# A transformer layer on eight cores: the first norm's transposes as transposing DMAs from SP, with scale and shift in place on DVE

## The chip, the cores and the metric

The kernel runs on the 8 NeuronCores of one Trainium2 chip. Each core computes one prompt sequence of 4096 rows and one short sample sequence of 64 rows; no core exchanges anything with another. The metric is the device time in microseconds of the slowest core, as the median of the runs of one comparison.

## The reference, cut to what matters

```python
def trunk_layer(x, c, pos, past, w):
    sh1, sc1, g1, sh2, sc2, g2 = ada_modulation(c, w['w_ada'], w['b_ada'])
    h = rmsnorm(x, w['norm1_g']) * (1.0 + sc1) + sh1            # the first norm
    z = h @ w['w_in']
    u, v, c_q, c_kv, k_r = jnp.split(z, IN_SPLITS, axis=-1)
    y_a = gmlp_mix(gelu(u), gelu(v), w['w_s'], w['b_s'])
    q = mla_queries(c_q, pos, ...); ckv = rmsnorm(c_kv, ...); krope = rope(rmsnorm(k_r, ...), pos)
    y_b = block-causal attention of q over keys and values made from ckv, krope (8 heads)
    x = x + g1 * (concat(y_a, y_b) @ w['w_out'])
    h2 = rmsnorm(x, w['norm2_g']) * (1.0 + sc2) + sh2
    gate, up = split(h2 @ w['w_ffn_in'])
    x = x + g2 * ((silu(gate) * up) @ w['w_ffn_out'])
    return x, ckv, krope, v
```

D_MODEL is 1024, D_FF 2816. The model dimension has to stand on the partitions before `h @ w_in`, so the normalised rows (128 rows x 1024) must be transposed. The scale `norm1_g * (1 + sc1)` and the shift `sh1` are vectors over the model dimension, so once the rows are transposed they are one scale and one bias per partition.

## The kernel before, in words

The work of a core is cut into blocks. Block 0 is the sample (64 rows); blocks 1 to 8 are 512 prompt rows each, four tiles of 128 rows. An engine's program is written out by hand, in order, as one loop over n = 0 to 9 (n = 9 holds only what is left of the feed-forward part). A block n has these stages:

1. `h @ w_in` for u and v out of the tile HT (L1160, L1169), HT holding the transposed first norm of the block: 8 chunks of [128 x 512] bf16. HT is read again for the latents at L1200 and L1207.
2. "Phase 2": latents, their norms, rope, transposes of queries and keys, in the order of the list P2.
3. "Phase 3": the attention, in K = 16 n units (24 in block 0). A head has U = 2 n units. In unit k PE does the scores of unit k + 2 (L1301), the values of unit k (L1312), and then a share of filler; ACT does the exponential (L1550).
4. The output projection: L1347 and L1351 for all of the eight PSUM banks, then L1356, which needs the last head, and DVE adds the result to the residual rows XB (L1816).

The filler is what class Fill plans for block n: the feed-forward part of block n - 1 (G: 352 matmuls at L1112 with tanh on ACT at L1459 and two DVE operations at L1684 and L1688; O: 176 matmuls at L1125 with DVE's L1697), and behind them a segment X. Fill gives the units of phase 3 equal shares of the filler, so that it ends after 95% of the units (`min(self.total, c + -(-(self.total - c) * (k + 1) * 20 // (19 * self.n3)))`). It uses the PSUM banks 5 to 7 in turn. Blocks 0 and 1 have no feed-forward filler: their X stands whole behind the last unit. In these two blocks, and in the first half of block 2, the weights are converted and stored for later use (SO, SF, `piece`), so DMA and DVE do much beside the layer itself.

The first norm of block n + 1 is made during phase 3 of block n. For each of its four tiles t, at unit K (t + 1) / 6 (`xslot`): SP loads the rows into XE (`e_load`, L711 to L716; the next load one unit after the norm of the tile before), ACT squares and sums (L1409), POOL makes the root (L894, L896), DVE writes the normalised rows to XN (`first_norm`, L1642) and counts v_exn. When all four are there, segment X follows: 32 PE transposes of [128 x 128] out of XN into PSUM (L1142), 8 to a bank, and per bank two ACT operations that scale, shift and write a [128 x 512] chunk of HT (L1467, counted by a_X). PE waits for a_X at the head of the next block.

At a head's end ACT copies its result out of PSUM (L1565), DVE takes the reciprocals of the denominators in two halves (L1790), SP copies them over 64 partitions with one DMA (RS<-RS, issued in `sp_program`), and DVE multiplies (`stack`, L1778). `stack` stands in DVE's program at a fixed unit, so DVE waits there for that DMA, and whatever is behind it too.

SP issues all DMAs of the kernel, in one program in order (all loads and stores go through the helper at L541), each when its semaphores allow it: weights for the filler (FR, a ring of 28 slots), keys and values (KR, VT, a ring of 6), the weights of the block's own projections (MR), rows of x, stores, and the broadcasts. SP's program follows the same units; within one unit the broadcast of a head comes first, then keys and values, then `e_load`, then filler weights.

## Time and profile before

| | us |
|---|---|
| median of 3 runs | 2600.18 (2599.79 to 2707.68) |
| the profiled execution | 2591.55 |
| span of its slowest core (core 1) | 2590.0 |
| spans of the 8 cores | 2562.3 to 2590.0 |
| PE / ACT / DVE busy in that span | 82% / 43% / 39% |
| DMA packets' share of the 16 engines' time (queue 1) | 61.8% |

The profile tells of one execution on core 1. "Busy" is the time in which an engine executes; matmuls are pipelined, so their durations overlap and a group's busy time is smaller than count times mean. The chain of waits is the path of work that ended last, followed backwards. The stages stand at these times of the span: block 0 from 172 us, block 1 from 305, block 2 from 537, block 3 from 817, block 4 from 1050, block 5 from 1294, block 6 from 1553, block 7 from 1831, block 8 from 2124, the rest of the feed-forward part from about 2400 to the end.

### The profile page before, as it was taken

The page shows a single profiled execution, that of the slowest core. Times are in us where ns is not written, and L with a number is a line of the kernel's source. Part 1 is how long each engine was busy: PE and PEld are TensorE (multiplying, and loading weights), DVE is VectorE, ACT ScalarE, POOL GpSimd, SP SyncE. Part 2 cuts the span into 40 slices and gives each one's busy share as a digit, 9 for nine tenths or more (in the row PEclk, how much of TensorE's full clock was granted, in tenths as well). Part 3 has the DMA queues.
Part 4 walks back from the last instruction along what each step waited for, and adds up shares of the span by engine and source line. Part 5 has one row for each costly group of instructions (what it writes and reads, how often), then busy time and mean ns, then how long its engine had stood idle before and what let it go on. Part 6 is the DMA issues. An engine that isn't in the chain of part 4 may idle for free.

```text
span 2590.0 us, 35562 instructions; the slowest of 8 cores (2562.3 to 2590.0 us)
## 1 busy us (share of the span) xinstructions
PE 2135.4 (82%) x11023; PEld 1006.9 (39%) x11023; DVE 1012.2 (39%) x1413; ACT 1102.1 (43%) x1648; POOL 451.5 (17%) x752
## 2 busy tenths in 40 slices
PE   3645642786698899899899989999999989999799
PEld 0212221243243444444444444444444445444444
DVE  1323155535353543444353435332443225322332
ACT  1322211333333354355445544556346654676210
POOL 4421043015000500240042004200240005000000
PEclk9766765898798999999999999999999999999899
DMA  6997767769967466555746563646555464345753
GB/s 190 243 280 202 251 197 222 152 184 267 243 167 202 156 142 155 153 158 139 183 132 179 126 159 133 178 102 165 152 164 124 111 169 140 104 105 139 223 209 126
DMA packets 286747, 442.07 MB, mean 171 GB/s; under 512 B 47967, under 2 KB 211487, under 8 KB 281958
## 3 DMA queue, kind: packets, MB, share of 16 engines
q1 hardware_dynamic: 286566, 439.80, 61.8%
q8 instruction: 96, 1.57, 0.2%
q14 instruction: 85, 0.70, 0.1%
HBM read 360.41 MB, written 70.71 MB: 166 GB/s over the span
## 4 chain that ended last, share of the span: by engine, by line
PE 62%; DMA 13%; issue 8%; DVE 6%; SPq 4%; ACT 4%; POOL 2%; DVEq 0%; ACTq 0%; POOLq 0%
PE ps L1112 18%; PE ps L1125 11%; PE ps L1312 8%; PE ps L1301 8%; SPq L541 4%; DMA RS<-RS 3%; DMA FR<-w_ffn_in 2%; PE ps L1169 2%; PE ps L1160 2%; PE ps L1347 2%; DVE SO L1634 2%; ACT RS L1550 1%; PE ps L1200 1%; DMA s_ffn_out<-SO 1%; PE ps L1351 1%
## 5 line engine op out<-in xcount | busy, mean ns | idle before, releaser
L1550 ACT ACTIVATE RS<-ps 128x1024 bf16<-128x1024 f32 (+2 forms) x600 | 570.8, 959 | 401.6 <-PE ps L1301 389.6
L1112 PE MATMUL ps<-H,FR 128*128 128x512 bf16 x2816 | 691.1, 385 | 27.2 <-DVE TG L1684 25.4
L1112 PEld LDWEIGHTS ps<-H,FR 128*128 128x128 bf16 x2816 | 271.7, 99 | 343.4 <-issue 59.8
L1312 PE MATMUL ps<-RS,VT 128*65 128x512 bf16 (+4 forms) x1288 | 336.7, 350 | 55.0 <-ACT RS L1565 47.1
L1125 PE MATMUL ps<-FR,AT 128*128 128x512 bf16 x1408 | 345.8, 379 | 1.5 <-DMA FR<-s_ffn_out 1.4
L1790 DVE RECIPROCAL RS<-RS 1x256 f32<-1x256 f32 (+1 forms) x144 | 223.6, 1573 | 273.5 <-ACT RS L1565 272.0
L894 POOL TENSOR_SCALAR SM<-SM 128x1 f32<-128x1 f32 (+3 forms) x132 | 33.5, 254 | 1574.8 <-ACT XN L1409 868.4
L1301 PE MATMUL ps<-QT,KR 96*128 96x512 bf16 (+1 forms) x1024 | 276.6, 361 | 28.5 <-ACT RS L1550 19.2
L1312 PEld LDWEIGHTS ps<-RS,VT 128*65 128x65 bf16 (+1 forms) x1288 | 129.0, 114 | 182.5 <-issue 80.9
L1125 PEld LDWEIGHTS ps<-FR,AT 128*128 128x128 bf16 x1408 | 135.2, 97 | 159.8 <-issue 5.8
L896 POOL TENSOR_TENSOR SM<-SM,CF 128x1 f32<-128x1 f32 (+3 forms) x132 | 190.3, 1442 | 19.6 <-POOL SM L894 0.2
L1459 ACT ACTIVATE TH<-ps 128x512 f32<-128x512 f32 (+1 forms) x198 | 109.6, 555 | 179.0 <-PE ps L1112 171.6
L1684 DVE SCALAR_TENSOR_TENSOR TG<-TH,ps 128x512 f32<-128x512 f32 (+1 forms) x198 | 124.8, 631 | 144.7 <-ACT TH L1459 142.0
L1778 DVE TENSOR_TENSOR VY<-RS 64x512 bf16<-64x512 f32 (+1 forms) x72 | 45.5, 632 | 312.5 <-DMA RS<-RS 312.2
L1688 DVE TENSOR_TENSOR AT<-ps,TG 128x512 bf16<-128x512 f32 x176 | 121.8, 692 | 113.7 <-PE ps L1112 102.3
L1301 PEld LDWEIGHTS ps<-QT,KR 96*128 96x128 bf16 x1024 | 91.9, 100 | 136.8 <-issue 43.3
L1160 PE MATMUL ps<-HT,MR 128*128 128x512 bf16 (+1 forms) x288 | 70.8, 415 | 49.9 <-DVE XB L1816 25.3
L1044 PE MATMUL ps<-SF,CF 128*2 128x512 f32 x192 | 102.1, 682 | 1.8 <-DMA SF<-w_ada 1.8
L1634 DVE TENSOR_TENSOR SO<-SF,GT 128x2048 bf16<-128x2048 f32 x30 | 68.4, 2322 | 56.2 <-DMA s_ffn_out<-SO 32.7
L1697 DVE TENSOR_TENSOR XB<-ps,XB 128x512 f32<-128x512 f32 (+1 forms) x66 | 45.6, 690 | 112.1 <-PE ps L1125 111.1
L1534 ACT ACTIVATE KO<-ps 96x1024 bf16<-96x1024 bf16 (+1 forms) x33 | 33.2, 1006 | 129.1 <-PE ps L1277 129.0
L1347 PE MATMUL ps<-MR,UY 128*128 128x512 bf16 (+1 forms) x264 | 73.2, 402 | 7.0 <-DMA MR<-s_wout 6.9
(160 smaller groups left out, 2106.8 us busy)
## 6 DMA issues: line engine op xcount, KB each, us to landing
FR<-s_ffn_in SPq DMA_DIRECT2D x176, 512.0 KB, 4.8
FR<-s_ffn_out SPq DMA_DIRECT2D x396, 128.0 KB, 3.2
SF<-w_ada SPq DMA_DIRECT2D x24, 1024.0 KB, 10.4
FR<-w_ffn_in SPq DMA_DIRECT2D x44, 512.0 KB, 7.1
KR<-s_k SPq DMA_DIRECT2D x112, 192.0 KB, 4.6
MR<-s_wout SPq DMA_DIRECT2D x18, 1024.0 KB, 6.7
XE<-x_p SPq DMA_DIRECT2D x32, 512.0 KB, 6.0
XB<-x_p SPq DMA_DIRECT2D x32, 512.0 KB, 6.0
```

Of the source, the lines that this page charges most:

```text
L896: e.tensor_tensor(out=out, in0=x, in1=half, op=ALU.pow).then_inc(sem, 1)
L1112: ins = e.matmul(PS[F.bank(b)](0, 128, 0, (1, fb.NQ)), lhsT=FR(0, 128, u * 512 + kc * 256 + part * 128, (1, 128)), rhs=h2_of(fb, kc), star ...
L1125: ins = e.matmul(PS[F.bank(b)](0, fb.rows, 0, (1, 512)), lhsT=at_of(fb, j, tt * fb.rows, fb.rows), rhs=FR(0, 128, u * 512, (1, 512)), star ...
L1160: ins = e.matmul(PS[c](0, 128, 0, (1, NQ)), lhsT=MR(0, 128, w + c * 1024 + kc * 128, (1, 128)), rhs=HT(0, 128, kc * TB, (1, NQ)), start=(k ...
L1301: ins = e.matmul(PS[k](0, rk, col % 512 + c0, (1, NQ - c0)), lhsT=buf(0, kp, ko, (1, rk)), rhs=QT(0, kp, h * TB + c0, (1, NQ - c0)), start ...
L1312: ins = e.matmul(PS[4](0, 65, c0, (1, NQ - c0)), lhsT=VT(0, rk, vo, (1, 65)), rhs=RSb(0, rk, pb + col + c0, (1, NQ - c0)), start=(w == 0 a ...
L1347: e.matmul(PS[i](0, rows, 0, (1, 512)), lhsT=UY(0, 128, g * TB + tt * rows, (1, rows)), rhs=MR(0, 128, oa + g * 1024 + half * 512, (1, 512 ...
L1550: e.activation(out=RSb(0, rk, pb + off, *dims), in_=PS[2 * (u % 2)](0, rk, off, *dims), func=AF.Exp, scale=SCALE).then_inc(S["a_exp"], 1)
L1634: ins = e.tensor_tensor(out=so(v, 0, (1024, 2), (1, 1024)), in0=sf(l, 0, (1024, 2), (1, 1024)), in1=GT(0, 128, v * 1024, (0, 2), (1, 1024) ...
L1684: e.scalar_tensor_tensor(out=TG(0, 128, 0, (1, fb.NQ)), in0=TH(0, 128, (i % 2) * TB, (1, fb.NQ)), scalar=1.0, in1=PS[F.bank(b)](0, 128, 0, ...
L1688: e.tensor_tensor(out=at_of(fb, i, 0, fb.NQ), in0=PS[F.bank(b + 1)](0, 128, 0, (1, fb.NQ)), in1=TG(0, 128, 0, (1, fb.NQ)), op=ALU.mult).th ...
L1790: e.reciprocal(out=den, in_=den).then_inc(S["v_rec"], 1)
```

## The change

Blocks 1 to 8 no longer have a segment X (the one for the last sample pass, n = 8, stays). In its place:

- SP issues one DMA with transposition per tile, 32 in all: XN tile t, [128 x 1024] bf16, into its 128 columns of all eight chunks of HT. It stands in the unit after the tile's norm, behind `e_load` for the next tile. It waits for v_exn of its own tile and for the last reader of HT (p_A), and counts ld_t.
- DVE, at unit 5 K / 6, waits for the four transposes and does eight operations in place on HT, [128 x 512] bf16 each, scale and shift in one (`first_rows`). It counts v_X, for which PE waits at the head of the next block.
- Before ACT writes XN again for the second norm, it waits for ld_t.
- With X gone Fill plans 528 positions in place of 560 for blocks 2 to 7, none for blocks 0 and 1; `fl0` to `fl2` are replaced by bgl0 to bgl2 (a renaming of semaphores, to make room for the two new ones).

```diff
-        for kind, B in [(k, B) for B in passes for k in "GO"] + ([("X", self.X)] if self.X else []):
+        for kind, B in [(k, B) for B in passes for k in "GO"] + ([("X", self.X)] if n + 1 == NBLK else []):
...
+        def turn(B, t):
+
+            q.wait_ge(S["v_exn"], B.c4 + t + 1)
+            q.wait_ge(S["p_A"], 2 * B.c4)
+            e.dma_start_transpose(out=HT(0, 128, t * 128, (TB, 8), (1, 128)), in_=XN(0, 128, t * D, (1, D))).then_inc(S["ld_t"], 16)
...
-                    for t in range(X.NT - 1):
+                    for t in range(X.NT):
                         if s == F.xslot(t) + 1:
-                            e_load(X, t + 1)
+                            if t + 1 < X.NT:
+                                e_load(X, t + 1)
+                            if not X.s:
+                                turn(X, t)
...
-                    q.wait_ge(S["a_X"], 4 * n)
+                    q.wait_ge(S["v_X"], n)
...
+                    q.wait_ge(S["ld_t"], 64 * min(n, 8))
                     e.activation(out=XN(0, P.rows, c * D, (1, D)), in_=XB(0, P.rows, xb_at(P.c4 + c), (1, D)), func=AF.Square, scale=1.0 / 32,
...
+        def first_rows(B):
+
+            q.wait_ge(S["ld_t"], 64 * B.n)
+            for fc in range(8):
+                ins = e.tensor_scalar(out=HT(0, 128, fc * TB, (1, TB)), in0=HT(0, 128, fc * TB, (1, TB)), scalar1=CF(0, 128, C_A[(0, 0)] + fc, (1, 1)),
+                                      scalar2=CF(0, 128, C_MOD + fc * 2, (1, 1)), op0=ALU.mult, op1=ALU.add)
+            ins.then_inc(S["v_X"], 1)
...
+                if F.X and not F.X.s and k == 5 * B.K // 6:
+                    first_rows(F.X)
```

Lines of the changed kernel are 9 to 21 higher than those of before: L1301, L1312, L1125 and L1347 of before are L1310, L1321, L1134 and L1357 there. PE in the last units of block 4, before the output projection (L1347); KR and KO are keys, FR<-AT is the O part of the filler, CB<-XN the transposes:

```order
L1125 MATMUL ps<-FR,AT 128x512 x5
L1142 MATMUL ps<-CB,XN 128x128 x2
L1301 MATMUL ps<-QT,KR 128x512 x2
L1312 MATMUL ps<-RS,VT 65x512 x2
L1142 MATMUL ps<-CB,XN 128x128 x6
L1301 MATMUL ps<-QT,KR 128x512 x2
L1312 MATMUL ps<-RS,VT 65x512 x2
L1142 MATMUL ps<-CB,XN 128x128 x7
```

and the same stage of the changed kernel, up to its output projection:

```order
L1134 MATMUL ps<-FR,AT 128x512 x6
L1310 MATMUL ps<-QT,KO 128x512
L1310 MATMUL ps<-QT,KO 128x384
L1321 MATMUL ps<-RS,VT 65x512 x2
L1134 MATMUL ps<-FR,AT 128x512 x4
L1310 MATMUL ps<-QT,KO 128x256
L1310 MATMUL ps<-QT,KO 128x128
L1321 MATMUL ps<-RS,VT 65x512 x3
```

The O part, which ended in unit 55 (of 0 to 63), now goes on to unit 60, and nothing of X stands in the last units. In the other blocks it moves in the same way, from unit 27 to 30 (of 32) in block 2, 41 to 45 (of 48) in block 3, and 97 to 106 (of 112) in block 7.

DVE at the end of block 0, before (L1642 the norm of the last tile, L1790 reciprocals, L1778 `stack`, L1613 a copy for the conditioning):

```order
L1642 TENSOR_SCALAR XN<-XE,SM 128x1024
L1790 RECIPROCAL RS<-RS 1x32
L1613 COPY TH<-ps 2x1024
L1790 RECIPROCAL RS<-RS 1x32
L1778 TENSOR_TENSOR VY<-RS 64x64
L1790 RECIPROCAL RS<-RS 1x32 x2
L1778 TENSOR_TENSOR VY<-RS 64x64
```

The same place of DVE in the changed kernel (these lines are L1661, L1809, L1797 and L1624 there; L1655 is `first_rows`):

```order
L1661 TENSOR_SCALAR XN<-XE,SM 128x1024
L1809 RECIPROCAL RS<-RS 1x32
L1624 COPY TH<-ps 2x1024
L1809 RECIPROCAL RS<-RS 1x32
L1797 TENSOR_TENSOR VY<-RS 64x64
L1809 RECIPROCAL RS<-RS 1x32
L1655 TENSOR_SCALAR HT<-HT,CF 128x512 x8
L1809 RECIPROCAL RS<-RS 1x32
L1797 TENSOR_TENSOR VY<-RS 64x64
```

The eight new operations stand between two reciprocals that followed each other before.

SP at the end of block 0, before:

```order
L541 DMA XE<-x_p 128x1024
L541 DMA SF<-w_ffn_out 128x2x1024 x2
L541 DMA RS<-RS 64x1x64
L541 DMA SF<-w_ffn_out 128x2x1024
L541 DMA RS<-RS 64x1x64 x3
L541 DMA MR<-s_wout 128x4096 x2
```

SP in the changed kernel (L722 is in `turn`):

```order
L541 DMA XE<-x_p 128x1024
L722 DMA_TRANSPOSE HT<-XN 128x8x128
L541 DMA SF<-w_ffn_out 128x2x1024 x2
L541 DMA RS<-RS 64x1x64
L722 DMA_TRANSPOSE HT<-XN 128x8x128
L541 DMA SF<-w_ffn_out 128x2x1024
L541 DMA RS<-RS 64x1x64 x3
L541 DMA MR<-s_wout 128x4096 x2
```

The two rows at L722 are new, between loads and broadcasts that keep their order.

## Rows read from the trace of the kernel before

**Rows 1.** The page: span, and the engines in the chain of waits

```profile
span 2590.0 us, 35562 instructions; the slowest of 8 cores (2562.3 to 2590.0 us)
PE 62%; DMA 13%; issue 8%; DVE 6%; SPq 4%; ACT 4%; POOL 2%; DVEq 0%; ACTq 0%; POOLq 0%
```

**Rows 2.** Groups by line and shape: count | busy us, mean ns | idle before

```profile
L1142 PE MATMUL ps<-CB,XN 128*128 128x128 bf16 x256 | 25.1, 242 | 2.4 <-DVE CF L1597 1.9 <-ACT HT L1467 0.2 <-DVE XB L1697 0.2
L1467 ACT ACTIVATE HT<-ps,CF 128x512 bf16<-128x512 bf16 x64 | 46.2, 807 | 3.4 <-PE ps L1142 3.4
L1710 DVE TENSOR_SCALAR H<-ps,CF 128x512 bf16<-128x512 bf16 x32 | 15.4, 537 | 45.8 <-PE ps L1186 45.6 <-issue 0.2
L1702 DVE TENSOR_SCALAR XN<-XB,SM 128x1024 bf16<-128x1024 f32 x32 | 23.9, 751 | 60.2 <-POOL SM L896 60.2
```

**Rows 3.** Windows of L1142, PE and weight loads: block 1, sum of blocks 1 to 7

```profile
305.00:537.00 232.00, 3.71 (x32) 3.25 (x32) 0.71 0.74 191
...
sum 1819.00, PE 21.34 PEld 17.18; mean PE 3.05 PEld 2.45
```

**Rows 4.** PE's waits, phase 3 of block 3 to block 7: us, times, longest

```profile
PE ps L1301 <- ACT RS L1550: 21.3, 17, 2.1
...
PE ps L1312 <- ACT RS L1550: 7.0, 7, 1.5
```

**Rows 5.** PE's waits, phase 3 of block 8

```profile
PE ps L1301 <- ACT RS L1550: 2.1, 1, 2.1
```

**Rows 6.** Timeline of PE, last head's projection, blocks 2 and 3: start, us

```profile
811.78 3.57 PE L1356 MATMUL ps<-MR,VY 128*128 128x512 bf16 x8 [9.14 <-DVE VY L1778]
...
1045.06 2.74 PE L1356 MATMUL ps<-MR,VY 128*128 128x512 bf16 x8 [2.43 <-DVE VY L1778]
```

**Rows 7.** Chain of waits, end of block 3: start, us, what

```profile
1024.73 8.69 DMA RS<-RS
...
1037.72 6.42 DMA RS<-RS
```

**Rows 8.** Timelines of DVE, SP and PE, end of block 0

```profile
282.21 0.75 DVE L1642 TENSOR_SCALAR XN<-XE,SM 128x1024 bf16<-128x1024 f32 x1 [4.29 <-POOL SM L896]
285.82 0.55 DVE L1790 RECIPROCAL RS<-RS 1x32 f32<-1x32 f32 x2 [0.42 <-ACT RS L1565]
...
290.03 0.89 SPq L541 DMA_DIRECT2D MR<-s_wout  x2
...
298.00 1.89 PE L1347 MATMUL ps<-MR,UY 128*64 128x512 bf16 x4 [6.93 <-DMA MR<-s_wout]
```

**Rows 9.** DMA issues: count, KB each, median us from issue to landing

```profile
s_ffn_out<-SO SPq DMA_DIRECT2D x44, 256.0 KB, 4.1
...
RS<-RS SPq DMA_DIRECT2D x64, 128.0 KB, 6.4
...
s_k<-KR SPq DMA_DIRECT2D x2, 768.0 KB, 14.2
...
o_kr_p<-SM SPq DMA_DIRECT2D x32, 16.0 KB, 1.5
```

**Rows 10.** Timeline of SP's queue, block 2: start, us

```profile
704.70 0.38 SPq L541 DMA_DIRECT2D XE<-x_p  x1
705.17 3.05 SPq L541 DMA_DIRECT2D FR<-w_ffn_in  x2
```

**Rows 11.** Timeline of DVE, end of block 1

```profile
501.44 0.75 DVE L1642 TENSOR_SCALAR XN<-XE,SM 128x1024 bf16<-128x1024 f32 x1 [1.62 <-POOL SM L896]
...
508.86 1.21 DVE L1613 COPY TH<-ps 2x1024 f32<-2x1024 f32 x1
...
515.44 0.18 DVE L1597 COPY CF<-ps 128x16 f32<-128x16 f32 x1
```

**Rows 12.** Window over phase 3 of block 3: PE, PEld, DVE, ACT, POOL, clock, DMA

```profile
870.00:1027.00 157.00, 147.91 (x767) 70.60 (x765) 72.58 (x89) 76.33 (x101) 26.02 (x35) 0.99 0.59 154
```

**Rows 13.** Waits of all engines over the whole span: us, times, longest

```profile
DVE VY L1778 <- DMA RS<-RS: 312.2, 60, 11.3
```

More of the change, by code:

```diff
@@ L292 @@
 p_F p_fo a_sg v_F a_X
-fl0 fl1 fl2 v_fi a_fi
+ld_t v_X v_fi a_fi
 ldx0 ldx1 ldx2 ldx3 ldx4 ldx5 sty0 sty1 sty2 sty3 sty4 sty5
@@ L671, in piece_load @@
                 q.wait_ge(S["a_fi" if (p - 3) % 2 else "v_fi"], (p - 3) // 2 + 1)
-            ld(FRf(0, 128, 4096 + 1024 * (p % 3), (128, 8), (1, 128)), w_fi.d(gu * DFF + j * 128, (5632, 128), (128 * 5632, 8), (1, 128)), S["fl%d" % (p % 3)])
+            ld(FRf(0, 128, 4096 + 1024 * (p % 3), (128, 8), (1, 128)), w_fi.d(gu * DFF + j * 128, (5632, 128), (128 * 5632, 8), (1, 128)), S["bgl%d" % (p % 3)])
         def piece_done(p):
@@ L1102, in fill @@
                             if i == 0 and fb.s:
-                                q.wait_ge(S["a_X"], 33)
+                                q.wait_ge(S["a_X"], 1)
                             elif i == 0:
@@ L1343, in pe_program @@
                     for b in range(1, 4):
-                        u = F.segs[-1].b0 + F.segs[-1].uses - b
-                        q.wait_ge(S[USE[u][0]], USE[u][1])
+                        if F.segs:
+                            u = F.segs[-1].b0 + F.segs[-1].uses - b
+                            q.wait_ge(S[USE[u][0]], USE[u][1])
                 for g in range(4):
@@ L1362, in piece @@
         u = FP[(1, "G", j)][0]
-        q.wait_ge(S["fl%d" % (p % 3)], 16 * (p // 3 + 1))
+        q.wait_ge(S["bgl%d" % (p % 3)], 16 * (len(range(p % 3, len(BG), NSF)) + p // 3 + 1))
         if j >= 4:
```

## The prediction

> **What bounds the kernel now.** I read the page first: the chain that ended last lies to 62% on PE, 13% on DMA, 6% on DVE and 4% on SP's queue [rows 1]. So the kernel is PE-bound over most of its length, and the question is where it is not. The groups by line give what the change touches: 256 transposes with 25.1 us of PE, 64 evacuations with 46.2 us of ACT [rows 2]. The windows show that each block holds 32 of the transposes [rows 3]. The waits of PE, taken from block 3 to block 7, show a second thing: PE waits 28.3 us for ACT's exponential [rows 4]. Block 8, which has no prompt rows to transpose, has only one such wait, 2.1 us at its start [rows 5]. Taking that as what every block has, 28.3 - 5 x 2.1 = 17.8 us in blocks 3 to 7, 3.6 each, belong to segment X: in the last units ACT has an exponential and a pair of evacuations of 0.8 us each per unit, more than PE has work. Last, PE waits for the last head in two blocks, 9.14 us in block 2 and 2.43 us in block 3 [rows 6]. At the end of block 3 the chain of waits goes through two broadcasts, 8.69 and 6.42 us, the head before last and the last one [rows 7].
>
> **Removed, blocks 2 to 7.** Here PE has filler to the end, so its time counts in full.
> - The transposes: 21.34 - 3.71 = 17.6 us of PE in six blocks [rows 3].
> - The waits on ACT at the tails of blocks 3 to 7: 17.8 us, as above. Filler now ends in units where ACT has just the exponential.
> - The wait in block 3: DVE takes the last head's reciprocals only after the broadcast of the head before it has landed. With the filler spread to unit 45 that head ends earlier against the block's end, and 2.4 us go. In block 2 the same wait is 9.1 us, but its late loads move closer to the end too; I take half, 4.6 us.
>
> Together 42.4 us. ACT's 46 us are otherwise off the path.
>
> **Removed, blocks 0 and 1.** In block 0 the output projection follows the transposes, but it starts at 298.00 only, 6.93 us after PE became free, since it waits for its weights, which SP issued at 290.03 [rows 8]. That is DMA's end, not PE's: nothing is gained. In block 1 the 3.7 us of PE [rows 3] are on PE's path, but the conversion of weights at the head of block 2 hangs on SP and DVE, which they don't shorten: nothing.
>
> **Added: the transposing DMA.** No row has one, so its time from issue to landing, T, is bounded. The lowest landing time of a kind is 1.5 us (16 KB), the highest 14.2 us (768 KB) [rows 9]. Each of these moves 256 KB; 256 KB stores take 4.1 us, and the broadcast RS<-RS, the one transfer from SBUF to SBUF, takes 6.4 us for 128 KB. I take T = 8 us, above the broadcast, whose row is the nearest because both its ends lie in SBUF. What SP spends on one, H, is 0.5 to 4 us in the rows of SP's queue (0.38 to 3.05 us for one or two loads [rows 10]); I take 2.
>
> On T two pages of the Trainium skill stand against each other. "VectorE: DVE Perf Modes", The three transpose paths, gives 390 ns for a 128 x 128 transpose on TensorE and 1309 ns for the DMA. For TensorE the trace has 242 ns, and one every 0.1 us in a row [rows 2]; for the DMA no run shows it. Eight of these one after another would be an estimate of 10.5 us and cost some 5 us more in blocks 0 and 1. The Trainium skill's "Advanced Engine Details and Errata", X-Bar Transpose (TRN2), has transposing DMAs as fast as plain ones. That would make T the 4.1 us of the stores, and the sum about 6 us better. My T stands between the two.
>
> **Added: eight operations on DVE.** From SBUF to SBUF the row has 751 ns for 1024 elements, half of that is 375 ns; out of PSUM, 512 elements take 537 ns [rows 2]. The lowest is 0.18 us for a copy of 16 columns [rows 11]. I take 8 x 0.375 = 3.0 us a block, between 1.4 and 4.3. In blocks 2 to 7 they stand at 5/6 of the units, beside the O part, whose banks last PE several microseconds, and the last transpose was issued a tenth or more of the block before: hidden, except for what pushes DVE's other work. For this and for 24 transposes beside other transfers I put 0.5 us a block, 3 us. PE's new wait (v_X) is never the last: the rows are done a sixth of the units ahead.
>
> **Where they are not hidden.**
> - Block 0. The fourth tile's norm ends at 282.96, so SP issues the transpose at 283.1 and it lands at 291.1. DVE comes to `first_rows` when it has done one of the two reciprocals of 285.82 [rows 8], at 286.1. It waits 5.0 and works 3.0 us; behind it stand the reciprocals of the last heads, behind these SP's broadcasts, and behind these the load of the weights that PE already waits for. So 8.0 us.
> - Block 1. The norm ends at 502.19 and the transpose lands at 510.3; DVE is there at 508.86 [rows 11]. 1.5 + 3.0 = 4.5 us, on the path of the reciprocals.
> - Block 2. The first of its four transposes stands between the load of XE at 704.70 and the weights at 705.17 [rows 10], in the part that DMA and SP set: 2 us of H. The other three come after it.
>
> Costs: 8.0 + 4.5 + 2 + 3 = 17.5 us. Gain: 42.4 - 17.5 = 24.9, say 25 us.
>
> Against the profiled execution's own 2591.55 us that is 2566.5. It was 8.6 us faster than the median of the runs shown, 2600.18; a comparison is made with medians, so **2575 us**. With T = 1.5 and the low DVE price blocks 0 and 1 cost 2.8 us, and with 1 us each for block 2 and the rest 2600 - 42.4 + 4.8 = 2563 comes out; with T = 14.2 and 4.3 us on DVE they cost 15.5 and 12.0, block 2 four: 2600 - 42.4 + 34.5 = 2592. The forecast's own range is 2560 to 2594. A measurement of this kernel can tell about 2%, 52 us, from no change.
>
> **Rivals.**
> 1. *A transpose holds SP's queue.* For: SP issues everything in order, and long issues occur already, 3.05 us for two loads [rows 10]. A transpose has many more and shorter pieces than a row copy. Against: each stands behind its head's broadcast, with two units or more to the next, and the filler's weights are loaded seven groups ahead. Price: a unit of block 3 lasts 157 / 48 = 3.3 us [rows 12], so a hold beyond 6.5 us delays the broadcast behind it, for which DVE already waits 60 times, 312 us in all [rows 13]. With a hold H, blocks 0 and 1 lose 8 (H - 4), since the loads of weights behind each of their eight transposes have some 4 us of slack; block 2 loses 2 H, and each of six blocks H - 6.5 at the closest of its broadcasts. This equals the gain (42.4 - 3) at H = 6.9 us: from there the change is slower. At H = 12 it is 64 + 24 + 33 = 121 us, so 2600 - 39 + 121 = 2682. The rows have no such hold, but none has this kind of DMA. 13%, and 10% for over 2%.
> 2. *The tail takes it back.* The O part now ends three to nine units nearer to the block's end, and with it the stores of y, the loads of the residual and the burst of weights. The last head's broadcast then goes beside them, and takes 8.7 us as the one before it does in block 3 [rows 7] and not 6.4; in blocks 4 to 7 PE's work before L1356 and this chain are nearly level. That costs 2.3 us or more in six blocks; with block 2's 9.1 us unchanged and 3 us of the removed waits coming back as waits for DVE, 14 + 4.6 = 19: 2594. Against: the broadcast is issued some 4 us after the last unit. 18%.
> 3. *The removed waits are not ACT's.* If PE's 17.8 us at the tails come from the thin units themselves (scores, values, nothing between them) they stay: the gain is 7 us, 2593. Block 8 speaks against it: its last units have as little filler, and no wait. 7%.
>
> That the transposes don't come off PE is excluded: the rows of the program show it.
>
> **How the numbers follow.** Forecast 62%, rivals 13, 18 and 7%. The forecast's own range lies within 2%, as do rivals 2 and 3. Faster by over 2% means under 2548: it needs T near its lower end, block 2's wait gone and more besides: 4%. Slower by over 2%, above 2652, is rival 1 with a hold over some 10 us: 10%. The rest, 86%, is within. The range goes from 2556, a little under the best of the bounds, to 2635, which takes in a hold of about 9 us; some 6% are left below and 12% above.
>
> **What would show each step.** PE's transposes at L1142 fall from 264 to 8; the waits for the exponential (L1550 before) fall to one of 2.1 us a block; L1356 no longer waits in block 3. The issue rows give T and H directly: near 8 and 2. In blocks 0 and 1 DVE's first in-place operation waits for the DMA, by about 5 and 1.5 us, in later blocks not at all; eight of them last 3.0 us. Blocks 3 to 7 each get 5 to 8 us shorter, block 0 8 us longer. Wrong it is if SP's queue stands in the chain behind a transpose (rival 1), if DVE's waits for RS<-RS grow at the tails (rival 2), or if PE's waits at the tails stay with no evacuations on ACT (rival 3).

## The result, and the profile after

The changed kernel took 2570.17 us (median of 4 runs, 2568.30 to 2571.29), the kernel before 2599.98 us on the same chip (4 runs, 2597.50 to 2707.68): a ratio of 0.9888, with a 95% interval of 0.9868 to 0.9907. It is 1.1% faster. In some executions of every kernel the cores of one die or of both have a lower granted clock and take some per cent longer (the 2707.68 us here, and cores 0 to 3 in the profiled run of xwfull below); ratios are of the other executions, and of xwfull only cores 4 to 7 are read. The profiled run took 2571.29 us. The page of the changed kernel, beside [rows 1] (span; DMA; the chain; then a line of the issues, whose last number is the median from issue to landing in us):

```profile
span 2569.8 us, 35043 instructions; the slowest of 8 cores (2535.7 to 2569.8 us)
...
q1 hardware_dynamic: 320358, 448.19, 65.6%
...
PE 64%; DMA 13%; issue 7%; DVE 6%; SPq 5%; ACT 3%; POOL 2%; DVEq 0%; ACTq 0%; POOLq 0%
...
HT<-XN SPq DMA_TRANSPOSE x32, 5.7
```

The shares of the chain are nearly as they were, a little more on PE and on SP's queue. A transposing DMA takes 5.7 us from issue to landing (8 had been assumed). The instructions of the tile HT on the slowest core (ns: lowest, median, highest; then first and last start) give what SP and DVE spend on the two new steps:

```profile
L1655 DVE TENSOR_SCALAR HT<-HT,CF x64: 403/407/416, 293.5 to 2056.4; 128x512 bf16<-128x512 bf16 x64
L722 SPq DMA_TRANSPOSE HT<-XN x32: 1223/1559/4525, 236.6 to 2032.9; - x32
```

One costs SP 1.56 us as a rule and at most 4.5. An in-place operation takes DVE 0.407 us, eight in a row 2.67 us.

**Where the time went, by block.** A block is taken here from its first matmul for u to the next block's. Each number is the median of the eight cores of the one profiled run (from the starts of those matmuls in the trace); the last column reaches to the end of the span.

| block | 0 | 1 | 2 | 3 | 4 | 5 | 6 | 7 | 8 and rest |
|---|---|---|---|---|---|---|---|---|---|
| before | 132.5 | 226.7 | 276.6 | 233.0 | 243.4 | 259.4 | 277.7 | 292.8 | 465.8 |
| after | 139.4 | 231.7 | 276.7 | 228.4 | 237.8 | 251.0 | 264.3 | 280.3 | 469.5 |
| difference | +6.9 | +5.0 | +0.1 | -4.6 | -5.6 | -8.4 | -13.4 | -12.5 | +3.7 |

Blocks 0 to 2 lose 12 us, blocks 3 to 7 gain 44.5, block 8 and the rest lose 3.7. The gain grows with the block, which a fixed number of transposes a block doesn't explain. PE's waits in blocks 3 to 7 of the changed kernel, on its slowest core (us in total, times, longest), beside [rows 4]:

```profile
PE ps L1169 <- DVE XB L1837: 16.3, 5, 3.8
PE ps L1310 <- ACT RS L1561: 10.6, 5, 2.1
PE ps L1366 <- DVE VY L1797: 10.2, 3, 4.9
PE ps L1279 <- POOL XN L1005: 9.3, 5, 1.9
PE ps L1321 <- ACT RS L1576: 6.3, 16, 0.6
PE ps L1121 <- DVE TG L1703: 5.3, 9, 2.2
```

and those of the kernel before, the row that [rows 4] do not have:

```profile
PE ps L1112 <- DVE TG L1684: 18.4, 16, 3.3
```

L1310 is the scores, which were L1301: from 17 waits with 21.3 us to 5 with 10.6, one of 2.1 us a block, as predicted. L1366 is the last head's projection, L1356 before: it waits 4.9 us in block 3, where 2.43 us [rows 6] were to go. And L1121, the G part, hardly waits for TG any more, which the prediction had not foreseen.

The same waits as sums over blocks 3 to 7, mean of the eight cores, for this and the kernels of the experiments (all waits of PE and PE busy in the same stretch, and lengths of the blocks as above, added up; "exponential" is ACT's operation that turns the scores into weights, "TG" the wait of the G part for DVE, "last head" the wait in front of its projection):

| us, blocks 3 to 7 | exponential | TG | last head | all waits | PE busy | length |
|---|---|---|---|---|---|---|
| before | 28.2 | 18.8 | 2.5 | 95.7 | 1206.3 | 1306.3 |
| after | 11.2 | 5.5 | 8.7 | 71.4 | 1188.0 | 1261.8 |
| sp560: after, spacing of before | 11.4 | 19.6 | 17.9 | 94.2 | 1197.3 | 1294.9 |
| xdve: before, evacuations on DVE | 11.2 | 19.1 | 16.9 | 93.4 | 1203.5 | 1301.2 |
| xlast: X behind the units, old spacing | 11.4 | 18.8 | 8.6 | 87.8 | 1205.2 | 1297.9 |
| xwide: X behind the units, new spacing | 11.2 | 5.0 | 0.8 | 71.7 | 1195.5 | 1271.1 |
| xwide100: the same over 39/40 | 10.6 | 8.3 | 1.0 | 72.4 | 1193.8 | 1269.5 |
| h2s100: DMAs from block 3, 39/40 | 10.6 | 8.4 | 7.9 | 75.1 | 1185.7 | 1263.0 |
| turns_too: before, and the DMAs | 28.4 | 18.9 | 3.3 | 97.9 | 1206.0 | 1307.5 |

### The profile page after: what moved, and what is told of

Read it like the earlier page. It is cut to its first block, busy times and chain, and to the rows that moved or that the text cites. A ratio compares the mean times of both kernels' runs of the same rounds, so it can differ in the third digit from the quotient of the medians.

```text
span 2569.8 us, 35043 instructions; the slowest of 8 cores (2535.7 to 2569.8 us)
## 1 busy us (share of the span) xinstructions
PE 2115.8 (82%) x10767; PEld 991.2 (39%) x10767; DVE 1030.4 (40%) x1477; ACT 1057.7 (41%) x1584; POOL 446.8 (17%) x752
## 4 chain that ended last, share of the span: by engine, by line
PE 64%; DMA 13%; issue 7%; DVE 6%; SPq 5%; ACT 3%; POOL 2%; DVEq 0%; ACTq 0%; POOLq 0%
PE ps L1121 19%; PE ps L1134 10%; PE ps L1321 8%; PE ps L1310 8%; DMA RS<-RS 4%; SPq L541 4%; DMA FR<-w_ffn_in 2%; PE ps L1178 2%; PE ps L1053 2%; PE ps L1169 2%; DVE SO L1645 2%; PE ps L1209 1%; DMA s_win_kv<-SO 1%; PE ps L1357 1%; DMA s_ffn_out<-SO 1%
## 5 line engine op out<-in xcount | busy, mean ns | idle before, releaser
L1121 PE MATMUL ps<-H,FR 128*128 128x512 bf16 x2816 | 693.7, 386 | 25.6 <-DVE TG L1703 24.0
L1121 PEld LDWEIGHTS ps<-H,FR 128*128 128x128 bf16 x2816 | 272.5, 99 | 339.9 <-issue 54.8
L1321 PE MATMUL ps<-RS,VT 128*65 128x512 bf16 (+4 forms) x1288 | 336.8, 350 | 47.3 <-ACT RS L1576 45.7
L1134 PE MATMUL ps<-FR,AT 128*128 128x512 bf16 x1408 | 349.3, 378 | 5.4 <-DMA FR<-s_ffn_out 5.2
L1809 DVE RECIPROCAL RS<-RS 1x256 f32<-1x256 f32 (+1 forms) x144 | 221.5, 1566 | 208.0 <-ACT RS L1576 207.0
L1310 PE MATMUL ps<-QT,KR 96*128 96x512 bf16 (+1 forms) x1024 | 277.6, 362 | 24.3 <-ACT RS L1561 13.6
L1134 PEld LDWEIGHTS ps<-FR,AT 128*128 128x128 bf16 x1408 | 135.3, 97 | 165.2 <-issue 11.4
L1321 PEld LDWEIGHTS ps<-RS,VT 128*65 128x65 bf16 (+1 forms) x1288 | 129.7, 115 | 175.5 <-issue 73.5
L905 POOL TENSOR_TENSOR SM<-SM,CF 128x1 f32<-128x1 f32 (+3 forms) x132 | 189.5, 1436 | 19.6 <-POOL SM L903 0.2
L1797 DVE TENSOR_TENSOR VY<-RS 64x512 bf16<-64x512 f32 (+1 forms) x72 | 45.5, 632 | 307.3 <-DMA RS<-RS 306.9
L1310 PEld LDWEIGHTS ps<-QT,KR 96*128 96x128 bf16 x1024 | 93.6, 101 | 138.5 <-issue 39.4
L1357 PE MATMUL ps<-MR,UY 128*128 128x512 bf16 (+1 forms) x264 | 71.3, 394 | 15.5 <-DMA MR<-s_wout 13.8
```

The lines of the kernel that those rows point to most:

```text
L905: e.tensor_tensor(out=out, in0=x, in1=half, op=ALU.pow).then_inc(sem, 1)
L1121: ins = e.matmul(PS[F.bank(b)](0, 128, 0, (1, fb.NQ)), lhsT=FR(0, 128, u * 512 + kc * 256 + part * 128, (1, 128)), rhs=h2_of(fb, kc), star ...
L1134: ins = e.matmul(PS[F.bank(b)](0, fb.rows, 0, (1, 512)), lhsT=at_of(fb, j, tt * fb.rows, fb.rows), rhs=FR(0, 128, u * 512, (1, 512)), star ...
L1310: ins = e.matmul(PS[k](0, rk, col % 512 + c0, (1, NQ - c0)), lhsT=buf(0, kp, ko, (1, rk)), rhs=QT(0, kp, h * TB + c0, (1, NQ - c0)), start ...
L1321: ins = e.matmul(PS[4](0, 65, c0, (1, NQ - c0)), lhsT=VT(0, rk, vo, (1, 65)), rhs=RSb(0, rk, pb + col + c0, (1, NQ - c0)), start=(w == 0 a ...
L1809: e.reciprocal(out=den, in_=den).then_inc(S["v_rec"], 1)
```

## The experiments

"Spacing" is the number of filler matmuls that Fill gives to each unit. The kernels of the experiments ran in three groups, each on another chip beside the kernel before: sp560, xdve, h2 and late01; xwide, turns_too, h2s100 and xwide100; copies_too, after_ctl, xlast and xwfull. So ratios to the kernel before on the same chip are what is compared. The block lengths of before are those of its one profiled run, on the chip of the first comparison. Lengths of blocks 0 and 1 differ by 4 to 6 us from one profiled run to the next where nothing in them has changed.

### sp560: the changed kernel with the spacing of before

```diff
-                m = min(self.total, c + -(-(self.total - c) * (k + 1) * 20 // (19 * self.n3)))
+                m = min(self.total, c + -(-(self.total + (32 if n + 1 < NBLK else 0) - c) * (k + 1) * 20 // (19 * self.n3)))
```

> The changed kernel, but the filler of blocks 2 to 7 is spread as before the change (as if 32 positions more were to come), so that it ends in the earlier units. Theory S (blocks 6 and 7 gained 13.4 and 12.5 us where 6.6 and 7 were expected because the filler is spread 6% wider, so that PE no longer waits for TG behind stack): the waits of PE for TG come back, about 5.0 us in block 7 and as much in block 6, both blocks get 5 to 7 us longer, the time is 2570 + 10 = 2580. Rival R (these waits went with segment X or by the transposes' other order, not by spacing): blocks 6 and 7 stay at 264 and 280 us, time 2568 to 2573. Side question: the wait for the last head in block 3, 2.4 us before and 4.9 after the change, stays at 2.4 or more if the spacing has nothing to do with it.

Ratio 1.0009 (0.9992 to 1.0025), where late01, the changed kernel but for the place of eight DVE operations, has 0.9875 on the same chip. The whole gain is gone, though the transposes are off PE and the evacuations off ACT. That is more than theory S had said (10 us), and rival R falls. Blocks 6 and 7 are 9.8 and 6.6 us longer than in the changed kernel, and 3 to 5 as well, by 5.8, 6.3 and 4.6. Against the kernel before, blocks 3 to 7 are still 11.4 us shorter (1294.9 for 1306.3): this is what the change brings there without its spacing, and it is about what it costs elsewhere. PE's waits in blocks 3 to 7, slowest core:

```profile
PE ps L1121 <- DVE TG L1703: 20.0, 17, 3.4
PE ps L1366 <- DVE VY L1797: 18.2, 4, 8.4
PE ps L1169 <- DVE XB L1837: 14.3, 5, 3.8
PE ps L1310 <- ACT RS L1561: 10.6, 5, 2.1
```

The waits for the exponential stay away. In their place PE waits for the last head, 8.4 us at the longest: it gets through the thin last units sooner and stands before the same broadcast, which lands 6.5 us after its issue in blocks 3 to 7, as in the kernel before. But that holds for the short blocks only: as the mean of the cores this wait is 8.7, 6.0, 2.7, 0.6 and 0 us in blocks 3 to 7, and blocks 6 and 7 are 3.6 and 5.9 us shorter than before. The waits for TG are back to those of before.

### xdve: the kernel before, evacuations on DVE

The PE transposes stay where they were in blocks 2 to 7; DVE scales, shifts and writes HT out of PSUM, ACT does nothing of X.

```diff
-                    self.act.setdefault(self.slot(g.i0 + 8 * k + 7), []).append(("X", g, k))
+                    (self.act if g.B.s or g.B.n < 3 else self.dve).setdefault(self.slot(g.i0 + 8 * k + 7), []).append(("X", g, k))
```

> The kernel before, with segment X in its place and its transposes on PE, but in blocks 2 to 7 the evacuations (scale and shift, eight a block) are done by DVE and not by ACT. Theory T (PE's waits for the exponential at the tails of blocks 3 to 7 come from ACT's evacuations of 0.8 us): the waits of PE for L1550's counterpart in blocks 3 to 7 fall from 28.3 to about 10.5 us, and the time from 2600 to about 2585, less if DVE's 4 us a block push the last heads' reciprocals. Rival N (they come from the thin units themselves): the waits stay above 20 us and the time at 2598 to 2602 or above.

Ratio 0.9990 (0.9969 to 1.0012). The waits, blocks 3 to 7, slowest core:

```profile
PE ps L1119 <- DVE TG L1700: 18.8, 17, 3.3
PE ps L1364 <- DVE VY L1801: 17.2, 4, 6.1
...
PE ps L1308 <- ACT RS L1558: 10.6, 5, 2.1
```

As to the cause theory T holds: without the evacuations on ACT the 17 us of waits go, with all the transposes still on PE. As to the time it falls: 14.4 us come back at L1364, the last head, and blocks 3 to 7 get only 5.1 us shorter. So the waits for ACT were not worth what they lasted. Block 7, with 0.2 us of wait at the last head, does get 4.3 us shorter.

### xlast and xwide: the kernel before with X behind the last unit

Both keep the PE transposes and the ACT evacuations and have no transposing DMA. X stands whole behind the last unit, in xlast with G and O spaced as before the change, in xwide as after it. In xlast:

```diff
-                m = min(self.total, c + -(-(self.total - c) * (k + 1) * 20 // (19 * self.n3)))
+                tt = self.total - (32 if n + 1 < NBLK and self.segs[-1].kind == "X" else 0)
+                m = min(tt, c + -(-(self.total - c) * (k + 1) * 20 // (19 * self.n3)))
```

and in xwide the last line is

```diff
+                m = min(tt, c + -(-(tt - c) * (k + 1) * 20 // (19 * self.n3)))
```

> The kernel before, with its PE transposes and ACT evacuations, but in blocks 2 to 7 the G and O parts are spread over the units as in the changed kernel (528 positions), and segment X stands whole behind the last unit. No transposing DMA. Theory W (what pays in blocks 3 to 7 is that the filler reaches further into the last units; X behind the last unit covers the wait for the last head): PE's waits of blocks 3 to 7 fall as in the changed kernel, for the exponential from 28 to 11 us and for TG from 19 to 6; the transposes stay, but stand where PE would wait for the last head; blocks 0 and 1 stay short. Ratio to the kernel before 0.984 to 0.988, as good as the changed kernel's 0.9888. Rival V (the gain needs the transposes off PE and ACT): PE waits for banks or for the evacuations behind the last unit, the ratio is 0.995 or more.

> The kernel with PE transposes whole behind the last unit (ratio 0.9831), but G and O spaced as before the change. It parts the two edits of that kernel. Theory S (the wider spacing brings the fewer waits for TG, 13 us in blocks 3 to 7, and takes away thin units): the waits for TG are 19 us again, the wait for the last head 8 to 15 us in spite of the transposes in front of it, ratio 0.995. Rival L (it is X's place behind the last unit that pays, since ACT's evacuations no longer stand among the exponentials): ratio 0.983 to 0.988.

xwide: ratio 0.9831 (0.9800 to 0.9861), so faster than before with nothing of the change but its spacing, and X moved behind the last unit. xlast: 0.9972 (0.9951 to 0.9994), on another chip. PE's waits of xwide, blocks 3 to 7, slowest core:

```profile
PE ps L1168 <- DVE XB L1833: 18.6, 5, 3.7
PE ps L1309 <- ACT RS L1559: 10.6, 5, 2.1
PE ps L1278 <- POOL XN L1004: 9.3, 5, 1.9
PE ps L1150 <- DVE XB L1714: 6.3, 2, 5.4
...
PE ps L1120 <- DVE TG L1701: 5.0, 9, 1.8
```

The last head (L1365 here) is not among them. The transposes stand where PE would have waited for it; 6.3 us are now spent in front of them (L1150), for the banks of the O part. Theory W holds in all its waits, with a ratio a little better than it said; rival V falls. In xlast the TG waits are 18.8 us and the last head's 8.6, though the transposes stand in front of it: rival L falls. Between xlast and xwide only the spacing differs, as between sp560 and the changed kernel, and both pairs agree: the TG waits go from 19 or 20 us to 5, and blocks 3 to 7 get 27 and 33 us shorter.

### h2, late01, turns_too, copies_too, after_ctl: what blocks 0 to 2 lost

h2 keeps the PE transposes for the first norms of blocks 1 and 2 alone:

```diff
-                            if not X.s:
+                            if X.n > 2:
                                 turn(X, t)
...
-                if F.X and not F.X.s and k == 5 * B.K // 6:
+                if F.X and F.X.n > 2 and k == 5 * B.K // 6:
                     first_rows(F.X)
```

> The changed kernel, but the first norms of blocks 1 and 2 (made during blocks 0 and 1) keep their PE transposes and ACT evacuations; transposing DMAs and in-place scale and shift only for blocks 3 to 8. Theory A (the change cost block 0 6.9 us and block 1 5.0 us by itself, through SP's queue, the landings and DVE): both lengths go back to about 132.5 and 227 us, and the time is 2570 - 12 = 2558. Rival B (blocks 0 to 2 are set by the DMA traffic of the weights' conversion, so that what block 0 and 1 gain is lost again in block 2): block 2 gets longer by what they get shorter, the time stays at 2568 to 2572. In between, 2560 to 2567, both hold in part.

late01 leaves the DMAs and moves only DVE's eight operations of blocks 0 and 1 behind the last head's product:

```diff
             for k in range(B.K, B.K + 5):
                 normalise(k)
+            if n < 2:
+                first_rows(F.X)
```

> The changed kernel, but in blocks 0 and 1 DVE's eight in-place operations stand behind the last head's product instead of at 5/6 of the units. Theory D (DVE's 2.7 us, in front of the reciprocals and products of the last heads, are the larger part of what blocks 0 and 1 lost): block 0 and 1 get 2.5 us shorter each, time 2565. Rival Q (SP's 1.2 to 4.5 us per transposing DMA and the slower landings are what they lost): both stay within 1 us, time 2569 to 2571. If PE then waits for the rows at the head of the next block, it gets longer: up to 2573.

turns_too is the kernel before with all of X, and the 32 transposing DMAs besides; ACT waits for them and overwrites what they wrote:

```diff
+                        if not fb.s:
+                            q.wait_ge(S["ld_t"], 64 * fb.n)
                         for fcl in range(8 if fb.s else 2):
```

> The kernel before with all of its transposes on PE and evacuations on ACT, and in addition the 32 transposing DMAs from SP, whose result in HT is overwritten by the evacuations (ACT waits for the DMAs first). Nothing is added on DVE. It shows the cost of the DMAs alone. Theory A (SP and DMA are what blocks 0 and 1 lost, 6.9 and 5.0 us, and DVE little of it): blocks 0 and 1 get 4 to 6 us longer each, blocks 2 to 7 about 1 us, ratio 1.004 to 1.006. Rival D (the cost was DVE's): ratio 0.999 to 1.001.

In copies_too the same 32 DMAs are plain copies:

```diff
-            e.dma_start_transpose(out=HT(0, 128, t * 128, (TB, 8), (1, 128)), in_=XN(0, 128, t * D, (1, D))).then_inc(S["ld_t"], 16)
+            e.dma_start(out=HT(0, 128, t * 128, (TB, 8), (1, 128)), in_=XN(0, 128, t * D, (128, 8), (1, 128))).then_inc(S["ld_t"], 16)
```

> As the kernel before with the 32 transposing DMAs added and their result overwritten (ratio 1.0043), but the added DMAs are plain copies of the same 256 KB from XN to HT, at the same places of SP's program. Theory P (it is the transposition, with its many small packets, that costs blocks 0 and 1 some 5 us each): the landings are 4 us or less and not 5.7, SP's time for one is under 1 us, ratio 1.000 to 1.002. Rival G (any further DMA there costs it, by its place in SP's order or its bytes): ratio 1.003 to 1.006.

after_ctl is the changed kernel as it is, beside copies_too:

> The changed kernel once more, as the measure for the other three of this call. Ratio to the kernel before 0.987 to 0.991 by both theories; blocks 0 and 1 about 139 and 232 us.

| | ratio (95% interval) | block 0 | block 1 | block 2 |
|---|---|---|---|---|
| before | 1 | 132.5 | 226.7 | 276.6 |
| xdve (blocks 0, 1 as before) | 0.9990 (0.9969 to 1.0012) | 131.9 | 227.4 | 281.0 |
| h2 (blocks 0, 1 as before) | 0.9842 (0.9813 to 0.9871) | 136.0 | 232.8 | 279.8 |
| after | 0.9888 (0.9868 to 0.9907) | 139.4 | 231.7 | 276.7 |
| after_ctl | 0.9868 (0.9834 to 0.9903) | 138.2 | 232.3 | 278.1 |
| late01 | 0.9875 (0.9849 to 0.9900) | 141.4 | 228.0 | 283.2 |
| turns_too | 1.0043 (1.0021 to 1.0065) | 138.8 | 230.3 | 279.9 |
| copies_too | 1.0042 (1.0019 to 1.0064) | 137.5 | 230.6 | 279.5 |

In block 0 the loss is clear. All runs in which it has the DMAs, sp560's 139.2 with them, lie from 137.5 to 141.4, and all without from 131.9 to 136.0 (xwide 133.3, xwide100 135.8, h2s100 132.0, xlast 135.4, xwfull 133.6): between the medians of the two groups lie 5.5 us. DVE's operations are not the cause: late01 moves them and turns_too has none, and neither is better. Nor is the transposition: plain copies cost as much, and theory P falls. The instructions at that line in copies_too and turns_too:

```profile
L722 SPq DMA_DIRECT2D HT<-XN x32: 642/660/2022, 240.3 to 2069.5; - x32
```

```profile
L722 SPq DMA_TRANSPOSE HT<-XN x32: 1232/1340/4444, 239.0 to 2079.0; - x32
```

A plain copy takes SP half the time as a rule, in block 0 2.9 us for all four and not 10.5, and changes nothing that can be told from noise. What both have is the wait in front, and a transfer of 256 KB. SP's waits in block 0, of turns_too and then of the kernel before (L1663 and L1642 are the norm that writes XN):

```profile
SPq L52 <- DVE XN L1663: 8.8, 2, 5.3
```

```profile
SPq L52 <- DVE XN L1642: 2.6, 1, 2.6
```

As the mean of the eight cores it is 1.8 us before, 9.4 after, 8.6 in turns_too, 8.2 in copies_too and 2.1 in h2. SP stands in front of `turn` until DVE has made the norm, and the broadcast of a head stands behind it; ACT's wait for VY at its copy of a head in block 0 goes from 28.1 us to 34.0 (34.3 in turns_too), and PE's for that copy, in blocks 0 and 1, from 28.9 to 34.3. The issues show how it goes on (mean of the cores, from the start of block 0, before and after): the last load of w_ffn_out, which stands behind the wait, is issued at 108.2 and at 114.3 us; so it comes right before the broadcast of a head (111.4 and 115.1 us), which then lands after 6.1 and not 3.5 us; and the weights of the output projection are issued at 117.0 and 123.3 us. That is block 0's loss. No run has the wait without a DMA behind it, so how much of the loss is the wait's and how much the transfer's beside the other loads is not shown.

Block 1 is not settled. With the DMAs it took 228.0 to 234.7 us, median 231.2, and without them 226.7 to 232.8, median 229.6; h2, whose block 1 is that of before, has 232.8. The loss of 5.0 us in the first comparison may be as much the run as the change. In block 2 the DMAs alone are not shown to cost anything: it takes 279.9 and 279.5 us in turns_too and copies_too, and 281.0 and 279.0 in xdve and xlast, which have no DMAs there. The ratio of turns_too, 1.0043, is 11 us, more than its 6.3 in block 0 and 1.2 in blocks 3 to 7, but where the rest lies can't be said. For the same reason h2's ratio, though the better one, can't be told from that of the changed kernel: theory A's 12 us are not shown, some 5.5 in block 0 are.

### h2s100, xwide100, xwfull: spread still further

The filler of blocks 2 to 8 goes over 39/40 of the units, in h2 (h2s100, shown here) or in xwide (xwide100, with tt in place of self.total), and over all of the units in xwide (xwfull, with `(k + 1) * 1 // self.n3`):

```diff
-                m = min(self.total, c + -(-(self.total - c) * (k + 1) * 20 // (19 * self.n3)))
+                m = min(self.total, c + -(-(self.total - c) * (k + 1) * 40 // (39 * self.n3)))
```

> As the kernel with transposing DMAs for blocks 3 to 8 only (ratio 0.9842), with the filler of blocks 2 to 8 spread over 39/40 of the units and not 19/20. Theory S (thin last units cost PE: what waits there is paid once more at the last head): the wait for the last head in blocks 3 to 7 falls from 9.6 to 5 us or less and the one for TG from 5.5 to 3 or less; ratio 0.980. Rival E (the O part's last additions on DVE now stand in front of the last reciprocals): the wait for the last head stays at 9 us or grows, the ratio is 0.984 or more.

> As the kernel with PE transposes behind the last unit and G and O spread as in the changed kernel, but spread over 39/40 of the units. Theory S: 0.2 to 0.4% faster than with 19/20, ratio 0.981 to 0.985. Rival E: no better than with 19/20, since DVE's additions of the O part and PE's transposes want the same three banks right behind the last unit.

> As the kernel with PE transposes behind the last unit and the filler over 39/40 of the units (ratio 0.9808), but over all of the units, in blocks 2 to 8. Theory S carried on: 0.979 to 0.981. Rival E (there is an optimum: the O part's last additions on DVE and their banks now stand in front of the last heads and of X): PE's waits in front of the transposes (L1142 before) grow by 2 us a block or more, ratio 0.984 or above.

h2s100: 0.9825 (0.9797 to 0.9853). xwide100: 0.9808 (0.9781 to 0.9835), with 2560.8 us the lowest median of all; its interval lies below the 0.9868 to 0.9907 of the changed kernel (and touches the wider one of after_ctl at 0.9834). The two are not to be told apart from each other or from xwide. In h2s100 the wait for the last head stayed at 7.9 us and the one for TG rose to 8.4, both against theory S.

xwfull: 0.9887 (0.9846 to 0.9928). Its blocks 5, 6 and 7 take 259.4, 276.0 and 285.7 us; in xwide100 they take 252.7, 267.7 and 283.2 (median of all cores). Core 4's waits, blocks 3 to 7:

```profile
PE ps L1120 <- DVE TG L1701: 17.3, 15, 3.3
...
PE ps L1150 <- DVE XB L1714: 8.1, 5, 1.9
```

So there is an optimum, as rival E says, but only in part for its reason: the wait in front of the transposes is 8.1 us, 1.6 a block (0.8 in xwide100, so it grew by less than the 2 us that rival E asked for), and the waits for TG are back as in the kernel before, in blocks 5 and 6 with 4.7 and 5.1 us. Wider spacing does not as such bring fewer of them: blocks 5 to 7 have 3.1, 5.2 and 5.1 us of them before, 0.4 each after, 0.4, 0.4 and 1.7 in xwide100. They seem to depend on where a G group falls against `stack`, which the spacing shifts; the rows of block 6 below show this for one wait, and no run moves `stack` alone.

## Why the prediction was right, and where it was not

2575 us were forecast, 2570.2 came; the sum was right within 5 us, and several of its terms were not. By block, the forecast had 33 us of gain in blocks 3 to 7 and 5 in block 2, against 12.5 lost in blocks 0 and 1 and nothing in block 8; the profiles have 44.5 and 0, against 12 and 3.7.

**The transposes, 17.6 us.** PE's busy time in blocks 3 to 7 fell by 18.3 us, some 15 of it the transposes, the rest less time at the lower clock. In block 2 it did not fall (214.4 to 214.8 us); why is open. But taken off PE they were worth less than they last: xwide100, which has all of them, takes only 6.5 us more in blocks 3 to 7 than h2s100. Behind the last unit they stand where PE would otherwise wait for the last head, 7.9 us there and 1.0 here.

**ACT's waits, 17.8 us.** Cause and size were right: 17.0 us went. The step that failed was to book them as time in every block. In blocks 3 and 4, and in part in block 5, they lie ahead of a chain that ends at a fixed place, the last head's broadcast, and the wait for that grew by 15.4 us in sp560 and by 14.4 in xdve. In block 7 hardly anything came back, 0 and 0.2 us. In these two kernels the price is set by PE's early arrival, since the broadcast lands after 6.5 us as before. In the changed kernel the O part fills the units near the end and only 6.2 us came back, and there the broadcast is slower too, as rival 2 says: it lands after 7.1, 9.1 and 7.9 us in blocks 3 to 5 (mean of the cores; 6.5 each before). The last head's broadcast of block 4 on the slowest cores, first in the kernel before, then in the changed one with what SP issued ahead of it (in the kernel before SP issued nothing in the 8 us ahead):

```profile
DMA to landing us min/median/max: 6.5/6.5/6.5
```

```profile
1274.79 6.68 SPq L541 DMA_DIRECT2D FR<-s_ffn_in  x5
1281.56 0.58 SPq L541 DMA_DIRECT2D XB<-x_p  x1
1282.33 0.64 SPq L541 DMA_DIRECT2D y_p<-XB  x1
1285.78 0.47 SPq L541 DMA_DIRECT2D RS<-RS  x1
```

```profile
DMA to landing us min/median/max: 9.1/9.1/9.1
```

The burst of weights, the load of the residual and the store of y are what rival 2 named. That they slow the broadcast is inferred from their place; no run takes them away.

**The wait for the last head, 2.4 us in block 3 and half of 9.1 in block 2.** Block 2's own wait is right (8.9 to 5.0 us, mean of the cores), but it brought no time: by the new spacing the waits for TG there rose from 8.8 to 15.9 us (15.6 in xwide), and all waits of block 2 together stayed at 61.7 and 61.5. Block 3 has the wrong sign: from 2.5 to 4.5 us, and block 4 got one of 3.2 us.

**Not foreseen: TG, 13.3 us.** This is about half of the growth of the gain from blocks 3 and 4 to blocks 6 and 7: from the mean of the first two to the mean of the last two the gain rises by 7.9 us, of which the TG waits that went make 4.2; another 2.6 are the new wait for the last head, which blocks 3 and 4 have and blocks 6 and 7 don't. The kernel before, core 1, in block 6 (start, us, then the idle time before it in brackets):

```profile
1690.81 0.47 SPq L541 DMA_DIRECT2D RS<-RS  x1
...
1697.31 0.68 DVE L1778 TENSOR_TENSOR VY<-RS 64x512 bf16<-64x512 f32 x1 [6.63 <-DMA RS<-RS]
1698.03 0.69 DVE L1684 SCALAR_TENSOR_TENSOR TG<-TH,ps 128x512 f32<-128x512 f32 x1
1698.82 0.69 DVE L1688 TENSOR_TENSOR AT<-ps,TG 128x512 bf16<-128x512 f32 x1
1698.86 1.44 PE L1112 MATMUL ps<-H,FR 128*128 128x512 bf16 x3 [3.27 <-DVE TG L1684]
...
1700.09 1.06 PE L1301 MATMUL ps<-QT,KR 96*128 96x512 bf16 x2
```

DVE stands at `stack` for the broadcast, issued at 1690.81; the operations that free the G group's banks are behind it, and PE waits 3.27 us. I had the wait of DVE in the rows [rows 13] and named it as rival 1's danger, but never asked who stands behind it today. In block 6 all waits of PE fell by 7.9 us and its busy time by 5.0, together 12.9 of the 13.4; in block 7 by 8.2 and 4.5, together 12.7 of the 12.5.

**Block 0, 8.0 us, block 1, 4.5, block 2, 2.** Measured were 6.9 in the first comparison and 5.5 over all runs, 5.0 that are not clear of the spread of the runs, and 0.1. That the first is near is luck, since the mechanism was wrong: DVE's first in-place operation waits in no block, and its place is indifferent. I had counted the landing as what is waited for, and not the wait of SP for the norm ahead of the issue, with SP's later work behind it. In block 0 the last transpose was issued at 289.27 and landed 3.8 us later, 0.4 us before DVE, busy until then, came to it at 293.45:

```profile
289.27 1.22 SPq L722 DMA_TRANSPOSE HT<-XN  x1
```

```profile
293.07 0.34 DVE L1809 RECIPROCAL RS<-RS 1x32 f32<-1x32 f32 x1 [0.41 <-ACT RS L1576]
293.45 2.67 DVE L1655 TENSOR_SCALAR HT<-HT,CF 128x512 bf16<-128x512 bf16 x8
```

**T and H.** T was 5.7 us (8 taken), H 1.56 (2 taken). The disturbance in blocks 3 to 7, 2.5 us by the forecast, is 1.2 us in turns_too, which is within the spread of the runs. On T the Trainium skill's "Advanced Engine Details and Errata", X-Bar Transpose (TRN2), was the nearer page: it has transposing DMAs as fast as plain ones; here the plain copy of the same bytes lands after 6.0 us (copies_too) and the transposing one after 5.8 (turns_too). The estimate of 4.1 us that I had made by it was too low, since it took the stores to memory as the plain ones (and with it blocks 0 and 1 would have been 5.4 us better, not 6). The estimate of 10.5 us from the Trainium skill's "VectorE: DVE Perf Modes", The three transpose paths, as eight single ones after one another, does not hold here: only the slowest landing of core 3, 10.1 us, comes near it.

**The rivals.** Rival 1: no issue was longer than 4.5 us (5.1 on any core), below the 6.9 from which it decides; in block 0 SP stood 9.4 us in the waits ahead and 10.2 us in the four issues; plain copies, with 2.9 us for the four, cost about as much, so the issue is not what counts. Rival 2: right in kind, and in blocks 3 to 5 with the slower broadcast that it names, but 6.2 us in all and not the 19 of its price (which leaves out the 3 us of returning waits that it names). Rival 3: xdve excludes it; the waits did belong to ACT.

So the change gained 1.1% because it shortened the plan by 32 positions and thereby shifted the filler: 33 of the 44.5 us of blocks 3 to 7 go when the spacing is put back, and the 11.4 that are left do not exceed what the change costs in the other blocks, so that with the spacing of before it gains nothing. The new spacing with X behind the last unit, without any DMA, gains 1.7%. That the gains overrated (ACT's waits, block 2) and those not foreseen (TG and the clock) nearly cancelled is luck.

## What to carry to other kernels

A wait that ends ahead of another wait is only worth the difference: before booking one as time, ask, block by block, what the engine waits for next, here the last head's broadcast. A change in the amount of filler is also a change of its spacing, so try that alone, first. Work that stands where the engine would wait anyway costs less than it lasts: here 15 us of transposes behind the last unit cost 6.5. A DMA put into an in-order queue brings the wait in front of it too, and all later issues stand behind that wait; ask what they are.

## What the runs showed of the hardware

A transposing DMA of [128 x 1024] bf16 within SBUF landed as fast as a plain copy of the same tile (5.8 and 6.0 us), at twice SP's time for the issue (1.34 and 0.66 us).

In the kernel before, the wait of PE for 3.27 us in block 6 went with 6.8 us at half the clock. Windows of core 1 of the kernel before (stretch, us, then busy time of PE, weight loads, DVE, ACT and POOL, granted clock, DMA share, GB/s):

```profile
1690.00:1695.00 5.00, 5.00 (x25) 2.32 (x24) 0.68 (x1) 2.75 (x3) 0.00 (x0) 1.00 0.55 19
1695.00:1700.00 5.00, 1.73 (x6) 0.52 (x5) 2.45 (x4) 1.51 (x2) 0.00 (x0) 0.79 0.68 178
1700.00:1702.00 2.00, 2.00 (x6) 0.80 (x5) 0.30 (x1) 0.70 (x1) 0.00 (x0) 0.50 0.00 0
1702.00:1704.00 2.00, 2.00 (x7) 0.66 (x5) 0.00 (x0) 0.33 (x1) 0.00 (x0) 0.50 0.00 0
1704.00:1706.00 2.00, 2.00 (x9) 0.88 (x8) 0.47 (x1) 1.02 (x1) 0.00 (x0) 0.82 0.00 0
1706.00:1708.00 2.00, 2.00 (x12) 1.06 (x11) 0.22 (x1) 1.47 (x2) 0.00 (x0) 1.00 0.74 237
```

The granted clock was 0.50, the lower of its two levels (1.2 GHz), from 1700 to 1704; the 0.79 and 0.82 of the stretches beside it are 2.1 and 0.7 us more at that level. Two score matmuls took 1.06 us there and 0.60 at full clock. About 1 us of the 6.8 lies within the wait; the 5.8 behind it are, by an estimate from these numbers, 2.9 us more of PE's time, for a wait of 3.3. All eight cores of this run have it in block 6. But the same wait does not always go with it: turns_too and copies_too have it in block 6 on all cores too, and on two and on one of them the clock fell there. So the rise of block 6's mean clock from 0.981 to 0.991 with the change is not shown to come from the wait that went.
